# A hybrid mixer and mixture-of-experts layer: last expert pass written apart, routing by max and match_replace, x loaded feature-major too, router columns as stationary operand, one decay level on half tiles

**Profile.** The page is one execution under the profiler, slowest core; times in us unless marked ns, Lnnn a source line. Parts: engine busy times, 40 slices in busy tenths (PEclk is TensorE's granted clock), DMA queues, the critical chain, the costliest instruction groups (busy, mean ns, idle before and its releaser), DMA issues.

```text
span 1765.4 us, 21502 instructions
## 1 busy us (share of the span) xinstructions
PE 1620.4 (92%) x8810; PEld 988.4 (56%) x8810; DVE 792.0 (45%) x1137; ACT 523.2 (30%) x753; POOL 7.6 (0%) x6
## 2 busy tenths in 40 slices
PE   8999999999999999999888888889798879788997
PEld 6888888888888888733233333233233333333586
DVE  5456676555554564444323232333232323232565
ACT  6553434445544344311111101111101011111364
POOL 0000000000010000000000000000000000000000
PEclk9999999999999999999899988999989899898999
DMA  8443444454455577499999999999999999999751
GB/s 345 172 173 143 170 164 172 162 191 150 184 197 213 192 276 325 167 433 432 430 433 432 431 433 431 432 432 430 433 431 431 433 431 431 432 431 431 326 195 67
DMA packets 27487, 556.93 MB, mean 315 GB/s; under 512 B 3120, under 2 KB 3504, under 8 KB 5808
## 3 DMA queue, kind: packets, MB, share of 16 engines
q1 hardware_dynamic: 27296, 556.21, 76.0%
q10 hardware_dynamic: 144, 0.04, 0.0%
HBM read 554.14 MB, written 2.10 MB: 315 GB/s over the span
## 4 chain that ended last, share of the span: by engine, by line
PE 62%; DMA 35%; ACT 1%; DVE 1%; issue 1%; SPq 0%; DVEq 0%; ACTq 0%
DMA arena<-in_w_gate 34%; PE acc L1356 12%; PE acc L1358 12%; PE acc L1357 12%; PE acc L1571 10%; PE big L1600 2%; PE big L1631 2%; PE big L1404 2%; PE big L1356 2%; PE big L1357 2%; PE big L1358 2%; DMA hT_all<-in_w_down 1%; PE mid L1556 1%; PE big L1530 1%; PE mid L1338 0%
## 5 line engine op out<-in xcount | busy, mean ns | idle before, releaser
L842 DVE TENSOR_TENSOR bite_lo<-ring,bite_hi 128x1024 fp32r<-128x1024 f32 x239 | 293.8, 1245 | 211.7 <-ACT bite_hi L474 210.9
L474 ACT ACTIVATE bite_hi<-ring 128x1024 fp32r<-128x1024 f32 x239 | 252.5, 1060 | 287.4 <-PE acc L1358 287.3
L1356 PE MATMUL acc<-bite_hi,hT_hi 128*128 128x512 f32 x832 | 328.5, 395 | 4.1 <-ACT arena L554 1.6
L1358 PE MATMUL acc<-bite_lo,hT_hi 128*128 128x512 f32 x832 | 324.5, 390 | 0.0
L1357 PE MATMUL acc<-bite_hi,hT_lo 128*128 128x512 f32 x832 | 324.5, 390 | 0.0
L1199 DVE TENSOR_TENSOR ring<-ring,big 128x512 f32<-128x512 f32 x248 | 170.4, 688 | 256.3 <-PE big L1600 256.3
L1571 PE MATMUL acc<-arena,small 128*32 128x512 f32 x1024 | 155.7, 765 | 100.1 <-DMA arena<-in_w_gate 97.9
L1600 PE MATMUL big<-work,small 128*128 128x512 f32 x512 | 228.6, 599 | 0.7 <-ACT work L696 0.7
L1356 PEld LDWEIGHTS acc<-bite_hi,hT_hi 128*128 128x128 f32 x832 | 156.6, 188 | 38.4 <-DVE bite_lo L842 4.6
L1358 PEld LDWEIGHTS acc<-bite_lo,hT_hi 128*128 128x128 f32 x832 | 156.6, 188 | 32.9
L1357 PEld LDWEIGHTS acc<-bite_hi,hT_lo 128*128 128x128 f32 x832 | 156.8, 188 | 31.2
(11 more groups left out here) (276 smaller groups left out, 1429.3 us busy)
## 6 DMA issues: line engine op xcount, KB each, us to landing
arena<-in_w_gate SPq DMA_DIRECT2D x31, 4096.0 KB, 23.1
ring<-in_halves SPq DMA_DIRECT2D x60, 2048.0 KB, 7.8
slot_b<-in_w_up SPq DMA_DIRECT2D x30, 4096.0 KB, 22.5
hT_all<-in_w_down SPq DMA_DIRECT2D x30, 4096.0 KB, 23.0
arena<-in_halves SPq DMA_DIRECT2D x6, 2048.0 KB, 8.1
arena<-in_w_up SPq DMA_DIRECT2D x1, 4096.0 KB, 17.9
slot_a<-in_w_down SPq DMA_DIRECT2D x1, 4096.0 KB, 12.0
slot_b<-in_w_gate SPq DMA_DIRECT2D x1, 4096.0 KB, 12.3
```

The source lines that it names most:

```text
L474: nc.scalar.activation(bite_hi[:, BITE * buf:BITE * (buf + 1)], src, ACT.Copy).then_inc(hi_ready, 1)
L842: tt(bite_lo[:, at], ring[g // PER_HALF % RING][:, quarter:quarter + BITE], bite_hi[:, at].bitcast(F32), ALU.subtract).then_inc(lo_ready, 1)
L1356: mm(dst, x_hi, y_hi, start=start, stop=False)
L1358: return mm(dst, x_hi, y_lo, start=False, stop=stop)
```

**Old kernel.**

- time, median of 3 runs: 1768.47 us (1767.42 to 1771.31)
- profiled execution, its own time: 1767.22 us
- its span: 1765.4 us
- PE busy: 1620.4 us (92%)
- DVE, ACT busy: 792.0 us, 523.2 us
- chain that ended last, by engine: PE 62%, DMA 35%, ACT 1%, DVE 1%
- matmul clock granted, mean: 0.959
- DMA rate, slices 18 to 37 of 40 (750 to 1633 us): 430 to 433 GB/s each
- DMA rate, slice 17 (706 to 750 us): 167 GB/s
- DMA rate, slice 1 (0 to 44 us), slice 2: 345 GB/s, 172 GB/s

**Computes.**

```python
h = rmsnorm(x, norm_mix_g)
hq, hf, hi, hog, mq, mk, mv, gate_a, gate_b = split(h @ w_in)       # 2048 x 11264
o_hgrn = hgrn2_mixer(hq, hf, hi, hog)       # scores = sum_k q[t,k] k[s,k] exp(b[t,k]-b[s,k]), s <= t
o_moba = moba_mixer(rope(mq), rope(mk), mv) # one causal block of 256
merged = sigmoid(gate_a) * (o_hgrn @ w_up_hgrn) + sigmoid(gate_b) * (o_moba @ w_up_moba)
x = x + merged @ w_out
hf = rmsnorm(x, norm_ffn_g)
g_sel = argmax(hf @ w_router_group)                       # 4 groups
e_logits = (hf @ w_router_expert)[g_sel]                  # 8 experts of the group
top_p, top_i = top_k(softmax(e_logits), 2)
weights = p_group * top_p / sum(top_p)
x = x + sum over both picks: weight * ((silu(hf @ w_gate[e]) * (hf @ w_up[e])) @ w_down[e])
x = x + sigmoid(rmsnorm(x, norm_ple_g) @ w_ple_gate) * (p @ w_ple_proj)
out = rmsnorm(x, norm_final_g)
```

**Modification.**

1. x is also loaded feature-major (`x_turned`), and ScalarE and VectorE split it from there; the TensorE turns of x at the start are gone. The rows of x are still loaded (another 2 MB), in two loads, for the squares.
2. Decay level 7 multiplies only the 64 x 64 quarter of each tile that its mask keeps.
3. Router: the 36 router columns are the stationary operand, the 256 tokens move; even and odd chunks of features go to partitions 0 to 35 and 64 to 99. Two copies and two small products with `both_rows` add both and turn them into logits by token.
4. Routing: the picks come from `max` and `match_replace` in place of two `first_max` chains; the counts take three products in place of five before they are read; the first window's columns are built from expert 0's positions alone, and keys and weights are worked out behind them.
5. Loads: expert 1's gate weights are loaded in three parts, the first when the last low part of the dense stage is made, the second when bite DENSE-2 is used; expert 1's down weights in two, the first at the middle of expert 0's gate product. `w_down` is stored by column blocks.
6. The last pass is written apart: no window for a next pass, four combines of the pass before ahead of its gate product and four behind it, down weights in four pieces with four results, and its own combines begun between the down products, in eight banks.

```diff
-            load_x(0)
+            load_x(0, 2, x_first_in)                 # from x_turned
             sp.dma_start(ring[0][:, 0:512], halves[0][:, 0:512]).then_inc(half_in, 16)
...
+            sp.dma_start(x_t[0], xv[0]).then_inc(x_rows_in[0], 16)
...
+            sp.dma_start(x_t[1], xv[1]).then_inc(x_rows_in[1], 16)
...
+            sp.wait_ge(lo_ready, DENSE)
+            sp.dma_start(slot_b[:, lower], second_gate[:, lower]).then_inc(b_first_in, 16)
+            sp.wait_ge(bite_used, DENSE - 2)
+            sp.dma_start(slot_b[:, third], second_gate[:, third]).then_inc(b_first_in, 16)
             sp.wait_ge(bite_used, DENSE)
-            load_gate(1, slot_b, b_in)
+            sp.dma_start(slot_b[:, fourth], second_gate[:, fourth]).then_inc(b_in, 16)
             load_up(1, slot_c, c_in)
+            sp.wait_ge(gate_half, 1)
+            sp.dma_start(slot_d[:, lower], second_down[:, lower]).then_inc(d_in, 16)
             sp.wait_ge(gate_done, 1)
-            load_down(1, slot_d, d_in)
+            sp.dma_start(slot_d[:, upper], second_down[:, upper]).then_inc(d_in, 16)
...
-            turn(0, 4)
+            pe.wait_ge(ident_in, 16)
             first_bite()
-            turn(4, 8)
...
-                    if block == 0 and i in (1, 2):
-                        turn(4 * i + 4, 4 * i + 8)
...
+                if n == LEVELS - 2:
+                    half = P // 2
+                    for h in range(HEADS):
+                        for b in range(2):
+                            at = P * (2 * h + b) + half
+                            ins = mm(big[0:half, at:at + half], k_h[:, h, P * b:P * b + half],
+                                     q_h[:, h, P * b + half:P * (b + 1)], start=True, stop=True)
...
-                    for j in range(4):
-                        k = 4 * c + j
-                        ins = mm(mid[:, 512 * t:512 * t + 36], xT[:, j, P * t:P * (t + 1)], wr[:, k, :],
-                                 start=k == 0, stop=k == DC - 1)
+                for j in range(4):
+                    k = 4 * c + j
+                    at = 64 * (k % 2)
+                    ins = mm(mid[at:at + 36, 0:TOK], wr[:, k, :], xT[:, j, :], start=k < 2, stop=k >= DC - 2)
+            def sum_logits():
+                for t in range(TT):
+                    ins = mm(mid[:, 512 + 36 * t:548 + 36 * t], logit_rows[:, P * t:P * (t + 1)], const("both_rows"),
+                             start=True, stop=True)
...
-            first_max(em, top_at[0], OH[0], EXPERTS)
-            then(tt(OH[0], OH[0], wide(first_at, EXPERTS), ALU.is_equal))
-            then(stt(em, OH[0], -1e30, em, ALU.mult, ALU.add))
-            first_max(em, top_at[1], OH[1], EXPERTS)
-            then(tt(OH[1], OH[1], wide(first_at, EXPERTS), ALU.is_equal))
-            tt(both, OH[0], OH[1], ALU.add).then_inc(s["onehot_ready"], 1)
+            best(0)                                  # nc.vector.max, top 8 of 32
+            then(best(1))
+            then(nc.vector.tensor_copy(picks[0][:, :, 0:2], top[:, :, 0:2]))
+            take(picks[0], 0)                        # nc.vector.match_replace
+            then(take(picks[0], 1))
+            tt(both, taken, em, ALU.not_equal).then_inc(s["onehot_ready"], 1)
...
+            then(tt(kept, pos[:, :, 0], far, ALU.add))
+            ts(sel[:, 0, :], iota, kept[:, 0:1], r[:, 0:1], ALU.is_equal, ALU.mult)
+            ts(sel[:, 1, :], iota, kept[:, 1:2], r[:, 1:2], ALU.is_equal, ALU.mult).then_inc(s["cols_ready"], 1)
...
-            for v in range(8):
-                combine(passes + (-1), v)
-                if v in (3, 5):
-                    turn_last((v - 3) // 2, passes)
+            last_expert(last)
+            last_down(0)
+            last_down(1)
+            last_combine(last, 0)
+            last_combine(last, 1)
+            last_down(2)
+            last_combine(last, 2)
+            last_combine(last, 3)
+            last_down(3)
+            turn_last(0, last)
+            last_combine(last, 4)
+            last_combine(last, 5)
+            turn_last(1, last)
+            last_combine(last, 6)
+            last_combine(last, 7)
```

More of the change, by code:

```diff
@@ L40 @@
 COUNTED = 8
+ABSENT = 3e38
+FAR = 1024.0
 ROWS_FROM = 2
@@ L113, with build_layer @@
 LEARNED_AT, N_LEARNED = columns(LEARNED)
-def build_layer(nc, x, pt, halves, ple_proj, learned, router, consts, masks, w_gate, w_up, w_down, g_final, out):
+def build_layer(nc, x, x_turned, pt, halves, ple_proj, learned, router, consts, masks, w_gate, w_up, w_down, g_final, out):
     with ExitStack() as ctx:
@@ L172, in slab @@
             return arena[:, 2048 * n:2048 * (n + k)]
+        x_feat = chunks(slab(4, 2), DC)
         q_T, k_T, f_T = slab(0), slab(1), slab(2)
@@ L236, in build_layer @@
         a_in, b_in, c_in, d_in, e_in = [sem(f"slot_{n}_in") for n in "abcde"]
+        piece_in = [sem(f"piece_in{n}") for n in range(4)]
+        piece_done = sem("piece_done")
+        b_first_in = sem("slot_b_first_in")
+        gate_half = sem("gate_half")
         gate_done, up_done, down_done = sem("gate_done"), sem("up_done"), sem("down_done")
         x_in = [sem(f"x_in{c}") for c in range(4)]
+        x_first_in, x_rows_in = sem("x_first_in"), [sem(f"x_rows_in{t}") for t in range(TT)]
         first_in = [sem(f"first_in{q}") for q in range(PER_HALF - 1)]
@@ L300, in _, with load_x @@
             xv = x.rearrange("(t p) d -> t p d", p=P)
-            xc = x.rearrange("(t p) d -> p t d", p=P)
-            x_cols = xtok[:, :].rearrange("p (t d) -> p t d", t=TT)
             early, late = CONST_AT["ident"]
             sp.dma_start(cst[:, early:late], consts[:, early:late]).then_inc(ident_in, 16)
-            def load_x(q):
-                w = slice(512 * q, 512 * (q + 1))
-                sp.dma_start(x_cols[:, :, w], xc[:, :, w]).then_inc(x_in[q], 16)
+            def load_x(first, last, landed_in):
+                sp.dma_start(x_feat[:, first:last, :], x_turned[:, first:last, :]).then_inc(landed_in, 16)
             def load_bite(q, landed_in):
@@ L387, in _ @@
             sp.wait_ge(s["tab_ready"], 1)
-            passes = sp.value_load(tab[0:1, PASSES:PASSES + 1], min_val=EXPERTS, max_val=MAX_PASSES)
-            with sp.Fori(3, passes) as n:
+            last = sp.value_load(tab[0:1, PASSES:PASSES + 1], min_val=EXPERTS - 1, max_val=MAX_PASSES - 1)
+            with sp.Fori(3, last) as n:
                 e = sp.value_load(tab[0:1, bass.ds(n, 1)], min_val=0, max_val=EXPERTS - 1)
@@ L397, in _ @@
                 load_down(e, slot_c, c_in)
+            e = sp.value_load(tab[0:1, bass.ds(last, 1)], min_val=0, max_val=EXPERTS - 1)
+            sp.wait_ge(gate_done, last)
+            load_gate(e, slot_e, e_in)
+            sp.wait_ge(up_done, last)
+            load_up(e, slot_b, b_in)
+            sp.wait_ge(down_done, last)
+            for n in range(4):
+                w = slice(D * n, D * (n + 1))
+                sp.dma_start(slot_c[:, w], w_down[one(e)].rearrange("e p f -> (e p) f")[:, w]).then_inc(piece_in[n], 16)
             def load_ple(i):
@@ L405, in _ @@
                 load_ple(i)
-            sp.wait_ge(up_done, passes)
+            sp.wait_ge(up_done, last + 1)
             sp.dma_start(g_fin, g_final.partition_broadcast(P)).then_inc(s["g_fin_in"], 16)
@@ L502, in turned_hi @@
                 for j in range(*part):
-                    act.wait_ge(s["hT_bank"], DC * (n // 2) + 2 * (j // 2) + 2)
+                    if n:
+                        act.wait_ge(s["hT_bank"], 2 * (j // 2) + 2)
+                    elif j in (0, 2):
+                        act.wait_ge((x_first_in, x_in[0])[j // 2], 16)
+                    elif j % 4 == 0:
+                        act.wait_ge(x_in[j // 4], 16)
                     into = hT_hi if n == 0 else h3_hi
-                    nc.scalar.activation(into[:, j, :], turned_at(n, j), ACT.Copy, scale=gain[:, j:j + 1])\
+                    src = x_feat[:, j, :] if n == 0 else turned_at(n, j)
+                    nc.scalar.activation(into[:, j, :], src, ACT.Copy, scale=gain[:, j:j + 1])\
                         .then_inc(s["hT_hi_out"], 1)
@@ L711, in _ @@
             act.wait_ge(s["tab_ready"], 1)
-            passes = act.value_load(tab[0:1, PASSES:PASSES + 1], min_val=EXPERTS, max_val=MAX_PASSES)
+            last = act.value_load(tab[0:1, PASSES:PASSES + 1], min_val=EXPERTS - 1, max_val=MAX_PASSES - 1)
             with act.Fori(2, PROJECT_AT) as m:
@@ L716, in _ @@
                 projected_out(v)
-            with act.Fori(PROJECT_AT, passes) as m:
+            with act.Fori(PROJECT_AT, last) as m:
                 expert(m)
-            act.wait_ge(up_done, passes)
-            act.wait_ge(gate_done, passes)
+            gate_out(last)
+            up_out(last)
+            turned_weights(last)
+            silu(last)
+            for n in range(4):
+                act.wait_ge(piece_done, n + 1)
+                nc.scalar.activation(y_sb[:, 512 * n:512 * (n + 1)], big[:, 512 * n:512 * (n + 1)],
```

(132 more changed lines are left out.)

82 lines of the change are left out of this document (50 added, 32 removed).

**After the run.** The kernel needs nearly the same time, 0.4% less.

The changed kernel takes 1761.09 us (median of 17 runs, 1759.29 to 1768.49); the kernel before took 1769.15 us beside it (17 runs). The ratio is 0.996, with a 95% interval of 0.9951 to 0.9968: faster by 8 us, where 18 us had been forecast. The profiled execution has a span of 1757.7 us, against 1765.4 before, at the same mean clock of 0.959.

The account below looks back on a forecast made before the run. The prediction took TensorE to bound the dense stage and a saturated DMA the expert passes. Dense stage 7.3 us, earlier loading with routing 4.7 and tail 6.2 summed to 18.2 us, giving 1750.5 us, range 1743 to 1760.

Parts of the forecast that it names:

- At the start the turns leave the path: 4 us: Dense stage's start: first four turns (1.10 us) and three later groups (0.87 us each, plus restarting) go; 4 us taken.
- Level 7: 3.57 us to about 1.8: Dense stage, decay level 7: columns and outputs halve, so its time falls from 3.57 us to about 1.8.
- way to a slower kernel: Both ends: 2 MB more x and early loads hold up ring, TensorE's clock stays low; about 1773 us, chance slower 0.02.
- The router product halves if the two column groups overlap: 1.5 us: Dense stage's router: 1.88 us per chunk halves on overlap; three chunks give 1.5 us as mean of both cases.
- Shorter picks, counts and columns: 1.8 us: Routing up to the gather: copies and summing products add about 1.2 us, shorter work removes about 3; gain 1.8 us.
- The down load begins at half of expert 0's gate product, loading is continuous 4.7 us earlier, and the passes' end moves with it: Expert passes: 3 MB go ahead in idle queue time, down load begins about 756.3; 4.7 us earlier, routing gain included.
- No next window, combines in the gate's wait, combines between the down products: 6.2 us: Tail: no next window (2.3 us) and moved combines bring the per-layer products' start from 1666.1 to about 1660; 6.2 us.

**Why the prediction was wrong.**

The prediction said 1750.5 us, 1743 to 1760; the kernel took 1761.1. The direction was right and the size was not: 18 us were forecast and 8 came. The main cause of the measured outcome is the start: there x is loaded twice, 2.1 MB more, the third ring load and the masks come late, TensorE stops for 4.1 us, and a forecast gain of 4 us became a loss of 1.9 us. This is 5.9 of the 10 us that are missing; the loads of the passes and the last pass lack 2.2 us each.

What was gained comes from several parts. In the two profiles they are the last pass up to the first turn between the per-layer products (4.0 us of the 7.7, about 2.1 of them clock), the dense stage's cheaper level and router products (3.3 us), and the routing with its loads (2.5 us). With the last pass alone put back the kernel took 1763.62 us, 2.8 us more by the ratios.

- **At the start the turns leave the path: 4 us.** This step failed; 1.9 us were lost, 5.9 us off the forecast, and in the profiles of three further kernels with the same start the loss was 1.5 to 3.6 us. The first product did come 2.9 us earlier (6.60 instead of 9.51 us), and then TensorE stopped for 4.1 us before bite 8 and took 0.43 us per matmul for the next 3.5 us, at half clock. The step counted TensorE's instructions and not the bytes: the change loads x twice, 2.1 MB more, into a queue that already ran at over 420 GB/s from 10 to 30 us, which is 5.0 us (an estimate from these two numbers). The third ring load and the masks landed at about 31 and 33 us, too late for bite 8. With those 2 MB left out, and ScalarE's wait for them, which had never held it, the time fell to 1754.97 us (ratio 0.9925 instead of 0.996), and the first turn of features came at 41.39 instead of 45.87 us. The bytes are shown as the cause. Even so that start is 2.6 us ahead of the kernel before and not 4: TensorE still stopped for 1.69 us, behind ScalarE. With x turned by TensorE again and the rest of the change kept, the time was 1760.19 us, a ratio of 0.9956, the same within the intervals. That VectorE's wait for the masks alone made the stop is ruled out: with that copy moved behind bite 14 the stop stayed, and the ring's own load ended it. The prediction named this mechanism as its way to a slower kernel (2 MB more of x holding up the ring) and gave it no weight in the sum. The Trainium skill, page "DMA: Bandwidth & Descriptors", section "Where 436 GB/s comes from", puts the ceiling of a core's SBUF ports at 435 GB/s; the traces agree, with 420 to 433 GB/s over 10 us wherever loads were queued. The same section of the Trainium skill also says that for transfers from HBM a limit of about 358 GB/s binds; here it did not, by the same numbers.
- **Level 7: 3.57 us to about 1.8.** The mechanism was right. It took 2.01 us and gave 1.4 us; a product with half the stationary and half the moving columns took more than half the time.
- **The router product halves if the two column groups overlap: 1.5 us.** They overlap: 0.99 us a chunk against 1.71 in the middle of the dense stage, 1.9 us in three chunks. The 1.88 us that the prediction took as the price of every chunk is that of the last one, behind the dense stage.
- **Shorter picks, counts and columns: 1.8 us.** From the last bite to the gather 1.0 us was gained. VectorE had the picks at 747.29 us instead of 749.21, but TensorE reached the counts at 748.14 us: in its order two projection products stand ahead of them, 3.51 us, and these had moved back behind the new summing of logits. The term was mis-sized because it followed VectorE's chain alone. The wait at that place was 0.85 us.
- **The down load begins at half of expert 0's gate product, loading is continuous 4.7 us earlier, and the passes' end moves with it.** From the last bite to the last gate product 2.5 us was gained, routing included. 3 MB did go ahead in idle queue time (317 instead of 56 GB/s from 730 to 742.5 us), but the queue then fell to 247 GB/s from 750 to 757.5 us, since the down load was issued only at 755.89 us. With expert 1's loads as before the kernel took 1762.45 us, and the interval overlaps that of the changed kernel. By the gate load awaited at about 1072 us the early loads brought the queue forward by 0.7 to 2.6 us; how much of this reaches the end stays open.
- **No next window, combines in the gate's wait, combines between the down products: 6.2 us.** It gave 4.0 us in the two profiles, about half of it clock, and 2.8 us by time. From the gate product of the pass before the last to the first turn it took 62.5 to 64.3 us in five profiles, 66.2 with the last pass as before and the rest changed, and 68.4 in the kernel before. The four combines moved into the gate's wait gave nothing clear: with all eight behind the gate product the time was 1761.85 us, 0.7 us more by the ratios and the same within its interval. They let TensorE wait for the up load instead, 2.60 us, after which the up product took 5.34 us instead of 3.64. The Trainium skill, page "TensorE: Matmul & The Clock Gate", Part 1, says that the slow clock is the default and activity releases it; the granted clock of 0.68 in that product agrees. But after 2.36 to 2.47 us of idle time at the same place three other runs kept the full clock (3.64 us).

**What to carry to other kernels.**

A transfer taken off the compute engine's hands is paid in the queue: before x is loaded twice, add up the bytes due by each deadline of the start at the rate that the trace shows there, since here 2.1 MB at 420 GB/s (5.0 us) cost more than the 4 us that the removed turns were to bring. When one wait stands in the chain, look at what lands next to it; removing the wait for the masks left a stop of 4.4 us that the ring's load ended. Follow an engine's own order beside the dependency chain: picks that came 1.9 us earlier waited 0.85 us for two projection products that stood ahead in TensorE's order. And compare several profiles before a part is given a size: the last stretch varied by as much as its gain.

**What the runs showed of the hardware that was not expected.**

- A load of 448 KB issued at 11.56 us landed after 21.75 us, with the loads issued ahead of it still under way; in the kernel before it took 17.8 us, and without the 2 MB of rows 18.1 us.
- fp32 products with 36 stationary columns on two column groups overlap: four products of 256 columns took 0.99 us in all, where eight with 128 stationary and 36 moving columns had taken 1.71 us. One after another they would take about 1.77 us, an estimate from eight combine products of 512 columns in 7.06 us.
- TensorE's clock at the start isn't the same from run to run for the same instructions: 0.43 us a matmul until 13.0 us in one profile, until 14.9 us in another whose first product came at the same time, within 0.1 us. Behind the stop before bite 8 the same slow matmuls lasted from about 3 us in one profile to about 6 us in another with the same start.
- The DMA-bound stretch of passes varied by up to 4.0 us between profiles with the same instructions and loads there (872.1, 875.6 and 876.2 us from first to last gate product), half of what the whole change brought. Up to the first turn between the per-layer products the same three took 907.3, 908.9 and 908.5 us: part of what one loses ahead of the last gate product comes back behind it.
